# Sample v spread by one selector matmul, squares of 17 norm blocks summed on GpSimd, GroupNorm's epsilon and mean product on GpSimd

**Profiler page.** How to read it: one execution, slowest core, us unless ns; L and a number is a source line. 1 busy time by engine, 2 the same in 40 slices (tenths; PEclk the granted TensorE clock), 3 DMA queues, 4 the chain that set the end, 5 groups by cost and what they waited for, 6 DMA issues and landing times.

```text
span 1731.6 us, 32565 instructions; the slowest of 8 cores (1726.8 to 1731.6 us)
## 1 busy us (share of the span) xinstructions
PE 1657.4 (96%) x11128; PEld 1061.3 (61%) x11128; DVE 990.0 (57%) x1868; ACT 581.9 (34%) x1060; POOL 401.7 (23%) x578
## 2 busy tenths in 40 slices
PE   6899999999999979999999999999999997999996
PEld 5566666555565546666666666665565654566665
DVE  4732222857766888788383464356776778422226
ACT  3521012244443453422343432342533444220122
POOL 3000000146657511011000000003656562000000
PEclk9999999999999989999999999999999999999998
DMA  8515434242334377678967998854234441343422
GB/s 182 120 26 97 83 70 80 50 74 58 66 62 81 68 198 196 184 177 188 234 170 175 247 235 215 229 159 72 52 81 94 71 86 37 62 86 64 81 41 99
DMA packets 55744, 201.32 MB, mean 116 GB/s; under 512 B 6688, under 2 KB 21024, under 8 KB 45840
## 3 DMA queue, kind: packets, MB, share of 16 engines
q0 software_dynamic: 15840, 103.82, 35.9%
q1 hardware_dynamic: 39600, 95.07, 16.1%
q10 hardware_dynamic: 144, 0.35, 0.1%
HBM read 256.69 MB, written 47.25 MB: 176 GB/s over the span
## 4 chain that ended last, share of the span: by engine, by line
PE 91%; DVE 5%; issue 2%; ACT 1%; POOL 1%; DMA 0%; DVEq 0%; ACTq 0%; POOLq 0%
PE pb L585 80%; PE po L585 4%; PE psU L585 3%; PE sx L585 3%; DVE xn L597 1%; PE sx L589 1%; DVE rstd L678 1%; DVE hB L597 1%; DVE hA L594 1%; DVE hB L594 0%; DVE stt L1034 0%; DVE stt L597 0%; DVE aff L594 0%; DMA cf_sb<-cf 0%; POOL hC L594 0%
## 5 line engine op out<-in xcount | busy, mean ns | idle before, releaser
L585 PE MATMUL pb<-xn,wring 128*128 128x352 bf16 (+3 forms) x5856 | 897.4, 309 | 8.3 <-DVE hB L594 4.9
L585 PEld LDWEIGHTS pb<-xn,wring 128*128 128x128 bf16 x5856 | 568.5, 98 | 301.0 <-issue 9.3
L585 PE MATMUL pb<-hC,wring 128*128 128x352 bf16 (+4 forms) x2576 | 392.2, 306 | 16.1 <-DVE hB L594 10.6
L594 DVE TENSOR_TENSOR hC<-pb,sg 128x352 bf16<-128x352 f32 (+3 forms) x270 | 136.9, 508 | 379.3 <-PE pb L585 361.5
L585 PEld LDWEIGHTS pb<-hC,wring 128*128 128x128 bf16 x2576 | 246.3, 98 | 141.0 <-issue 22.5
L605 ACT ACTIVATE sg<-pb 128x352 bf16<-128x352 f32 (+3 forms) x270 | 121.5, 452 | 521.8 <-PE pb L585 502.5
L597 DVE SCALAR_TENSOR_TENSOR U<-U,psU 128x1024 f32<-128x1024 f32 x128 | 155.4, 1214 | 33.3 <-PE psU L585 16.0
L594 DVE TENSOR_TENSOR hB<-pb,hB 128x352 f32<-128x352 f32 (+4 forms) x200 | 96.3, 498 | 91.4 <-PE pb L585 87.8
L120 POOL DMA_DIRECT2D wring<-w_gu x44 | 24.4, 555 | 484.2 <-PE pb L585 423.7
L594 DVE TENSOR_TENSOR hA<-pb,hA 128x352 f32<-128x352 f32 (+1 forms) x192 | 95.4, 511 | 70.1 <-PE pb L585 68.6
L585 PE MATMUL pb<-wring,xn 128*128 128x512 bf16 (+1 forms) x544 | 128.8, 379 | 0.0
(11 more groups left out here) (136 smaller groups left out, 1533.5 us busy)
## 6 DMA issues: line engine op xcount, KB each, us to landing
wring<-w_gu POOLq DMA_DIRECT2D x44, 1024.0 KB, 11.2
U<-sret SPq DMA_DIRECT2D x64, 512.0 KB, 7.8
nrs<-U SPq DMA_DIRECT2D x64, 512.0 KB, 7.3
wring<-w_in POOLq DMA_DIRECT2D x24, 1024.0 KB, 10.7
wring<-w_d POOLq DMA_DIRECT2D x16, 768.0 KB, 10.2
wring<-w_d POOLq DMA_DIRECT2D x16, 640.0 KB, 10.7
wring<-w_out POOLq DMA_DIRECT2D x8, 1024.0 KB, 12.5
hA<-xT SPq DMA_DIRECT2D x2, 1408.0 KB, 13.0
```

What stands on the lines that cost most here:

```text
L585: return P.op('pe', lambda h: h.matmul(out, lhsT=lhsT, rhs=rhs, start=start, stop=stop), reads=reads, writes=writes, cost=passes * max(_fr ...
L594: return P.op(eng, lambda h: h.tensor_tensor(out=out, in0=a, in1=b, op=op), reads=reads, writes=writes, cost=cost)
```

**Starting point.**

- time, median of 3 runs: 1735.33 us (1734.45 to 1736.95)
- profiled execution, its own time: 1733.19 us
- its span, slowest core (all cores): 1731.6 us (1726.8 to 1731.6 us)
- TensorE (PE) busy: 1657.4 us, 96%
- VectorE (DVE) busy: 990.0 us, 57%
- ScalarE (ACT) busy: 581.9 us, 34%
- GpSimd (POOL) busy: 401.7 us, 23%
- chain that ended last, by engine: PE 91%, DVE 5%, issue 2%, ACT 1%, POOL 1%
- granted TensorE clock, all cores: 0.988 to 0.990

**Reference program.**

```python
def rmsnorm(x, g):
    y = xf * lax.rsqrt(jnp.mean(xf * xf, axis=-1, keepdims=True) + EPS)
    return y * g
def swiglu(x, w_gate, w_up, w_down):
    return (jax.nn.silu(x @ w_gate) * (x @ w_up)) @ w_down
# retention of the sample group: one token for each of 128 sequences, 4 heads, state 256 x 512
#   o  = (q.k) v + gamma * q s0
#   s1 = gamma * s0 + k^T v          (an output, 512 KB for each sequence and head)
# per-head GroupNorm over 512 value channels
    mu = jnp.mean(of, axis=-1, keepdims=True); var = jnp.var(of, axis=-1, keepdims=True)
    on = (of - mu) * lax.rsqrt(var + EPS) * gn_w + gn_b
    return (jax.nn.silu(g) * on) @ w_out, s
```

**Modification.** One selector matmul copies sequence b's row of v to all 128 partitions; VectorE then adds k (a column of scalars, held divided by gamma) times that row to the state, in two halves, each from one PSUM bank. ScalarE casts this state for the product with q (q is held multiplied by gamma), then multiplies it by gamma in place before the store. The masks of k are gone. In 17 norm blocks (three each in the pooling norm of the second half, the norms before both retention layers, the norm before the second half's first FFN and the final norm of the first half, and two of the final norm of the second half) ScalarE's squares are summed by GpSimd into one tile and one ones-matmul follows. In GroupNorm the addition of epsilon and the product of mean and scale go from VectorE to GpSimd.

```diff
+        sel = SB("sel", [128, 16, 128], BF16)
+        ksf = SB("ksf", [128, 4, 2, 16], F32)
+        PU = [('psU', 0), ('psU', 1)]
+        accA = (aff[:].rearrange("p a b -> p (a b)"), ['aff'])
+        accB = (SB("accb", [128, BW], F32), ['accb'])
+
+        def square_sum(T, c, c0, n, acc):
+            a, ak = acc[0][:, 0:n], acc[1]
+            if c == 0:
+                aact(a, T.f(c, c0, n), ACT.Square, T.fk(c, c0, n), ak)
+                return None
+            o, ok = square(T, c, c0, n, 'act', sqR.next())
+            if c < 7:
+                tt('pool', a, a, o, ALU.add, ak + ok, ak)
+                return None
+            return a, o, ak + ok
+
+        def last_sum(x, out, outk):
+            tt('pool', out, x[0], x[1], ALU.add, x[2], outk)
...
-        def rms_stats(c0, n):
+        def rms_stats(c0, n, tiles=range(8)):
-            for c in range(8):
-                mm(pb[:, 0:n], onesb[:], xn[:, c, c0:c0 + n], c == 0, c == 7, ['onesb'] + xk(c, c0, n), [pk])
+            for c in tiles:
+                mm(pb[:, 0:n], onesb[:], xn[:, c, c0:c0 + n], c == tiles[0], c == tiles[-1], ['onesb'] + xk(c, c0, n), [pk])
...
         def norm_after(T, wcol, tag, acc=None):
             def after(m, b, c0, n):
+                if acc is not None:
+                    x = square_sum(T, m, c0, n, acc)
+                    if m == 7:
+                        last_sum(x, xn[:, 0, c0:c0 + n], xk(0, c0, n))
+                        norm_soon(T, wcol, b, c0, n, tag, [0])
+                    return
...
-            dve(lambda h: h.tensor_scalar(out=s[0:n, 8:9], in0=s[0:n, 7:8], scalar1=EPS, scalar2=None, op0=ALU.add), [sk], [sk], 150)
+            P.op('pool', lambda h: h.tensor_scalar(out=s[0:n, 8:9], in0=s[0:n, 7:8], scalar1=EPS, scalar2=None, op0=ALU.add),
+                 reads=[sk], writes=[sk], cost=230)
             tt('pool', s[0:n, 8:9], s[0:n, 8:9], mhalf[0:n, 0:1], ALU.pow, [sk, 'mhalf'], [sk])
+            P.op('pool', lambda h: h.tensor_scalar(out=s[0:n, 9:10], in0=s[0:n, 6:7], scalar1=s[0:n, 8:9], scalar2=-1.0,
+                                                   op0=ALU.mult, op1=ALU.mult), reads=[sk], writes=[sk], cost=260)
...
-            stt(s[0:n, 9:10], s[0:n, 6:7], -1.0, s[0:n, 8:9], ALU.mult, ALU.mult, [sk], [sk])
...
             def unit_a(b):
-                    if b % 4 == 1 and b < 13:
-                        mk_kmask(b // 4 + 1)
                     s_load(u + 2)
                     t, k = uv(u % 4, 0, 1024)
                     tv = t.rearrange("p (c e) -> p c e", c=2)
+                    pv, pvk = psU[:, b % 2, :], ('psU', b % 2)
+                    mm(pv, sel[:, b, :], vx[h][:, :], True, True, ['sel', ('vx', h)], [pvk])
                     for c in range(2):
-                        mm(psU[:, c, :], kmask[b // 4 % 2][:, b % 4, c * 128:(c + 1) * 128], vx[h][:, :], True, True,
-                           [('kmask', b // 4 % 2), ('vx', h)], ['psU'])
-                    stt(tv, tv, gam[h], psU[:], ALU.mult, ALU.add, ['psU'] + k, k)
-                    P.dma('sp', [(nrs[b, h], t)], reads=k, semkey=('sst', u % 4), is_out=True)
+                        stt(tv[:, c, :], pv, ksf[:, h, c, b:b + 1], tv[:, c, :], ALU.mult, ALU.add, [pvk, ('ksf', h)] + k, k)
             def unit_b(b):
                     acopy(snb[b % 2][:], tv, k, [('snb', b % 2)])
+                    aact(t, t, ACT.Copy, k, k, scale=gam[h])
+                    P.dma('sp', [(nrs[b, h], t)], reads=k, semkey=('sst', u % 4), is_out=True)
```

More of the change, by code:

```diff
@@ L423, in build_program @@
         snb = [SB("snb%d" % i, [128, 2, 512], BF16) for i in range(2)]
-        kmask = [SB("kmask%d" % i, [128, 4, 256], BF16) for i in range(2)]
-        kdS = [SB("kdS%d" % i, [128, 256], BF16) for i in range(4)]
+        sel = SB("sel", [128, 16, 128], BF16)
+        ksf = SB("ksf", [128, 4, 2, 16], F32)
         vx = [SB("vx%d" % i, [128, 512], BF16) for i in range(4)]
@@ L592, in tt @@
             n = _free(out)
-            cost = 150 + 1.05 * n if eng == 'dve' else 300 + 1.6 * n
+            cost = 150 + 1.05 * n if eng == 'dve' else 570 if op == ALU.pow else 300 + 1.6 * n
             return P.op(eng, lambda h: h.tensor_tensor(out=out, in0=a, in1=b, op=op), reads=reads, writes=writes, cost=cost)
@@ L696, in rms_xn, with norm_steps @@
                         xnver[x] = tag
-        def norm_steps(T, wcol, b, c0, n, tag):
+        def norm_steps(T, wcol, b, c0, n, tag, tiles=range(8)):
             box = []
             def s1():
-                box.extend(rms_stats(c0, n))
+                box.extend(rms_stats(c0, n, tiles))
             def s2():
@@ L710, in norm_steps, with norm_soon @@
             return s1, s2, s3
-        def norm_soon(T, wcol, b, c0, n, tag):
-            s1, s2, s3 = norm_steps(T, wcol, b, c0, n, tag)
+        def norm_soon(T, wcol, b, c0, n, tag, tiles=range(8)):
+            s1, s2, s3 = norm_steps(T, wcol, b, c0, n, tag, tiles)
             S.later(2, s1)
@@ L716, in norm_soon, with final_soon @@
             S.later(4, s3)
-        def final_soon(T, b, c0, n, ycol, t0=2):
+        def final_soon(T, b, c0, n, ycol, t0=2, tiles=range(8)):
             box = []
             def s1():
-                box.extend(rms_stats(c0, n))
+                box.extend(rms_stats(c0, n, tiles))
             def s2():
@@ L858, in go @@
                     def go():
[L859 to L867, removed]
+                        pb, pk = SX.take()
+                        o, ok = sqR.next()
+                        last_sum(box['x'], o[:, 0:n], [ok])
+                        mm(pb[:, 0:n], onesb[:], o[:, 0:n], True, True, ['onesb', ok], [pk])
+                        box['r'] = rms_root(pb, pk, n)
+                        SX.free()
                     return go
@@ L872, in go @@
                         for c in range(lo, lo + 4):
-                            box[c] = square(B, c, c0, n, 'act', sqR.next())
+                            box['x'] = square_sum(B, c, c0, n, accB)
                     return go
-                steps.extend([sq(0), sq_mm(0), sq(4), sq_mm(4)])
+                steps.extend([sq(0), sq(4), sq_mm(4)])
                 def xstep(g, j):
@@ L1005, in ffn, with norm_after @@
                         wrel(g[2])
-        def norm_after(T, wcol, tag):
+        def norm_after(T, wcol, tag, acc=None):
             def after(m, b, c0, n):
+                if acc is not None:
[4 more added lines that the diff above has]
+                    return
                 square(T, m, c0, n)
@@ L1225, in go @@
                         for c in range(2):
-                            mm(psU[:, c, :], kd[:, c * 128:(c + 1) * 128], va, True, True, kdk + vk, ['psU'])
-                        stt(S3v, S3v, gam128[h], psU[:], ALU.mult, ALU.add, ['psU'] + s3k, s3k)
+                            mm(psU[:, c, :], kd[:, c * 128:(c + 1) * 128], va, True, True, kdk + vk, PU)
+                        stt(S3v, S3v, gam128[h], psU[:], ALU.mult, ALU.add, PU + s3k, s3k)
                         if i < 7:
@@ L1270, in meta_a @@
                     aact(kdx[0:32, :], ptb[0:32, :], ACT.Copy, [ptk, 'cf'], ['kdx'], scale=cf[0:32, C_KDECM + h:C_KDECM + h + 1])
-                    acopy(kdS[h][0:32, :], ptb[0:32, :], [ptk], [('kdS', h)])
                     SX.free()
@@ L1274, in meta_a @@
                     q2 = R.bf(c_).rearrange("p (k n) -> p k n", k=2)[:, :, 0:16]
-                    acopy(qsf[:, h, :, :], q2, R.bk(c_, 0, 0, 16) + R.bk(c_, 1, 0, 16), [('qsf', h)])
+                    aact(qsf[:, h, :, :], q2, ACT.Copy, R.bk(c_, 0, 0, 16) + R.bk(c_, 1, 0, 16), [('qsf', h)], scale=gam[h])
+                    R, c_, _ = qt(h, 2)
+                    k2 = R.bf(c_).rearrange("p (k n) -> p k n", k=2)[:, :, 0:16]
+                    aact(ksf[:, h, :, :], k2, ACT.Copy, R.bk(c_, 0, 0, 16) + R.bk(c_, 1, 0, 16), [('ksf', h)], scale=1.0 / gam[h])
                 def meta_b():
                     for c in range(2):
-                        mm(psU[:, c, :], kdx[:, c * 128:(c + 1) * 128], vx[h][:, :], True, True, ['kdx', ('vx', h)], ['psU'])
-                    dve(lambda hh: hh.tensor_copy(out=S3v, in_=psU[:]), ['psU'], s3k, 1220)
+                        mm(psU[:, c, :], kdx[:, c * 128:(c + 1) * 128], vx[h][:, :], True, True, ['kdx', ('vx', h)], PU)
+                    dve(lambda hh: hh.tensor_copy(out=S3v, in_=psU[:]), PU, s3k, 1220)
                     acopy(SBF[1][0], S3v, s3k, SBF[1][1])
@@ L1394, in begin @@
                        [('qsf', h), 'cf'], ['qm'])
-                mk_kmask(0)
                 if first:
@@ L1398, in begin @@
                     s_load(16 * h + 1)
[L1400 to L1404, removed]
             def unit_a(b):
@@ L1465, in build_program @@
             mset(vx[h][:], 0.0, [('vx', h)])
-            mset(kdS[h][:], 0.0, [('kdS', h)])
         mset(kdx[:], 0.0, ['kdx'])
@@ L1502, in build_program @@
         wrel(wprec)
-        ffn(A, 0, NA, 'F00', norm_after(A, C_NM1, 'R0'), n_outer=3, first=(HB,))
```

(28 more changed lines are left out.)

**Forecast.** TensorE was taken to bound the kernel (91% of the last chain, busy 96% of the span). Removing 33 to 41 us of its work, less 5 and 2 us, was given as net 27 to 34 us: 1705 us, range 1693 to 1722.

**Effect.** The edit cost 1.1% of the run time.

The kernel after takes 1756.32 us (median of four runs), beside 1734.89 us before: ratio 1.0113, 95% interval [1.0097, 1.0130]. It is 1.1% slower, where 1705 us was forecast. One of the four runs (1914.17 us) was disturbed, with a whole die at a lower clock; disturbed runs are left out of all ratios and of what is said of single cores, but count in the median times, which moves these by 1.1 us at most.

The account below looks back on a forecast made before the run.

Parts of the forecast that it names:

- the 18 us that 119 matmuls less should save: 17 norm blocks going from eight ones-matmuls to one: 119 matmuls fewer, 22 us at 185 ns or 18 us at 153 ns.
- work taken from TensorE should shorten the span nearly one for one: Sample group stretch, 600 to 1140 us, TensorE busy 527 of 540 us: 33 to 41 us removed should nearly all show.
- what the change adds lies beside the path: GpSimd's 119 adds (110 us beside 402 busy) and ScalarE's 64 scalings (67 us beside 582) run off the path.
- half a dozen of the blocks may show an add of 1 us, 5 us back: Norm blocks: each sum ends an add later, about 1 us; half a dozen may show it, costing 5 us.
- the sample group gives 15 to 19 us, less 2 us for the later store: Spreading v over sample keys: 64 of 128 matmuls go, 15 to 19 us; state store 1 us later, 2 us taken.
- The strongest way to the other side: GpSimd adds queue behind weight loads, ScalarE stalls, TensorE waits some 2 us at each of 17 blocks: 1742 us; slower 0.08.

**Why the prediction was wrong.**

The main cause: summing the squares on GpSimd costs 13 us instead of saving 13 to 17. With all the change but these sums the kernel took 1728.43 us; with them, in a measurement where no core fell to a clock of 0.81, 1741.25 us; before the change it took 1734.4 to 1734.5 us beside these. The first measurement, 1756.32 us, holds 15 us more, which came with such a clock on two cores. The forecast was 1705 us. Against the 18 us that 119 matmuls less should save at the 153 ns of a stream, those 13 us make a loss of 31: some 10 by contention, as GpSimd's adds slow the VectorE operations that run beside them, and some 20 in other ways, of which 12 are seen at two ends of layers, in one of them by a new order of the queues.

- **That work taken from TensorE should shorten the span nearly one for one.** This step failed for the norm blocks. In that second measurement TensorE's busy time did fall by 22 us (1657.4 to 1635.4 us, where 33 to 41 us were forecast), but the span rose by 5 us in the profiled run, so 27 us of idle time came in. A busy share of 96% told what TensorE did on average, not what it would wait for at the ends of the layers, where VectorE frees its PSUM banks; before the change it already stood idle for 11 us between 600 and 760 us. With the waits came a lower clock: the granted clock stood at its half level (1.2 GHz) for 57 us of a core's span (median of eight cores), against 43 us before and 43 us without the sums, and the added stretches lie close behind TensorE's waits at the ends of the layers. Had TensorE been busy throughout, 14 us more at half clock would cost 7 us; this is an estimate.
- **That what the change adds lies beside the path.** This step failed too, for some 10 us. GpSimd kept pace as forecast; the adds did harm without anyone waiting for them. Seven adds for each norm block whose result nobody reads, put into the kernel without sums, raised it from 1728.43 to 1738.70 us. Eight VectorE operations with two SBUF operands took 4.05 us before and 6.43 us beside four of the adds; with six of a block's seven adds cut to 8 of 352 columns, in the same queues, they took 4.06 us, and the kernel 1732.01 us. TensorE's wait behind them went 4.33, 7.51, 4.89 us. Operation by operation, in the trace of core 7 with the change: of the 104 such operations of the norm on 352 columns, the 83 beside no two-input operation of GpSimd took 576 ns, and the 15 that one covered for more than half took 1107 ns (medians). VectorE's adds into hA and hB, which read one operand from PSUM, weren't slowed: 524 ns beside none (163 of them), 517 ns where covered (91). The Trainium skill, "SBUF — State Buffer", section "Who interferes with whom", says that a VectorE instruction with two SBUF inputs contends with a GpSimd instruction that reads SBUF, and that one with at most one SBUF input, outside the 2-port modes, does not; the trace agrees on both.
- **That half a dozen of the blocks may show an add of 1 us, 5 us back.** The term was mis-sized. With short adds the kernel still took 3.6 us more than without sums, although it has 119 matmuls less. Some 20 us are thus lost in other ways than the length of the shortened adds. The largest piece is the end of the second half's first FFN, which takes 34.6 us before, 36.6 us without the sums, 45.9 us with them and 43.7 us with short adds. There the queues were put in another order: three of VectorE's norm operations stand between the reciprocal and the last two sample states (none without the sums), whose product TensorE has next in its queue, and eight norm operations stand in one piece ahead of the adds that free the banks. TensorE waited 3.4 us for the states and 2.4 us for the banks with short adds, 0.8 and 0.5 us without the sums. The granted clock of the stretch was 0.89 instead of 1.00 with the sums, and 0.92 with short adds. The stretch between the two long FFNs goes the same way: 20.3 us before, 20.9 us without the sums, 24.1 us with them, 25.6 us with short adds. Together these two are 12 us longer with short adds than without the sums. That the order does it is shown for the first of them, by the waits; what the chain of adds does elsewhere, with the last one of each block still whole, was not parted from it.
- **That the sample group gives 15 to 19 us, less 2 us for the later store.** Its mechanism was right, its size too high. Without the sums, the two long FFN stretches with the sample group are 5.2 and 6.6 us shorter (250.45 to 245.26 us, 248.01 to 241.38 us), 12 us for 64 matmuls. The two retention layers gained 2.5 to 3 us each, which the forecast didn't count; with only the sums put into the kernel before, where GroupNorm was as before, they didn't. GroupNorm was not changed alone, so that the gain is its own is not shown. It has a price too, which the forecast put at nothing: with it TensorE stands idle for 6.6 us, not 0.9 us, ahead of the transposes of GroupNorm's output. And the slowest core counts: without the sums the median core gained 10.5 us, the time 6 us.
- **15 us of the measured 1756 us have another source.** In three runs of the first measurement one pair of cores (4 and 5, or 0 and 1) had a mean clock of 0.967 to 0.969. In the profiled one their clock first showed 0.81 at 631 us, within a wait of TensorE (7.5 us on core 4), and held it from about 640 to 789 us; core 7 waited as long and never showed it. The same kernel again, seven runs: no such pair, 1741.25 us, ratio 1.0038 [1.0026, 1.0049]. Neither the sums alone nor the rest alone showed it, but one disturbed run of the kernel with adds that nobody reads (1768.11 us) had cores 2 and 3 at 0.965 and 0.964. What sets it off stays open; it can't be laid on the change as shown.

The strongest way to the other side, GpSimd's queue held by weight loads, with a time of 1742 us, had the wrong mechanism: no such wait shows in the trace at the adds, which mostly waited for ScalarE's squares. That the second measurement lies 1 us from it is luck. In the forecast's own sum, 33 to 41 us less 5 and 2 leave 26 to 34 us, not 27 to 34; nothing hangs on it.

**What to carry to other kernels.**

An engine that stands idle is not free: before work is moved to GpSimd, look at what VectorE runs beside it, and count its operations with two SBUF operands as slower for as long (here 576 ns became 1107 ns), above all where TensorE waits for VectorE. Price a saving by the wait that ends last in each stretch, ends of layers included, and not by the busy share of the whole span. Where a program orders the queues by costs, a change of a few operations reorders the ends of stages; run the same order with the new work made short, and the new work with no reader, to part contention from order.

**What the runs showed that was not expected.**

A granted clock of 0.81 is neither the full clock nor half of it, the two levels (2.4 and 1.2 GHz) between which it moved everywhere else in these traces. It held for 148 and 150 us on two of a die's four cores, while the other two ran at 1.00, and ended with TensorE still busy. The Trainium skill, "TensorE: Matmul & The Clock Gate", section "Seeing it yourself", tells of a peak-current limiter at 13/16 of the clock that takes a whole die once three of its cores run dense matmuls; the level agrees, the extent doesn't, for in the kernel before all eight cores ran matmuls at 1.00 from 100 to 600 us and again from 800 to 1150 us, TensorE busy 99% of both.

In the fastest kernel the cores lie further apart. Without the sums, VectorE's state updates on cores 3 and 4 of one run (third figure: idle time ahead of them, and what ended it):

```profile
L598 DVE SCALAR_TENSOR_TENSOR U<-psU,ksf,U 128x512 f32<-128x512 f32 x128 | 95.1, 744 | 10.5 <-DMA U<-sret 4.5 <-DVE U L598 0.5 <-PE pb L586 0.3
```

```profile
L598 DVE SCALAR_TENSOR_TENSOR U<-psU,ksf,U 128x512 f32<-128x512 f32 x128 | 95.0, 744 | 6.0 <-DVE U L598 0.5 <-PE pb L586 0.3
```

Core 3 waited 4.5 us for state loads that core 4 did not, and ended at 1724.1 us beside 1713.9 us. The spans of that run lie 13 us apart, those before 5 us. Why the loads came late on one core and not on the other is not shown.
